# Where TensorE waits for the sums of an MLP's way up before its way down, in a two-layer encoder trunk

### What is the reference?

```python
D_MODEL = 1024; SEQ = 1024; DEPTH = 2; D_FF = 4 * D_MODEL

def squared_relu_mlp(h, w1, w2):
    return jnp.square(jax.nn.relu(h @ w1)) @ w2

for layer in range(DEPTH):
    h = rms_norm(x, mix_norm[layer])
    if layer % 2 == 0:
        x = x + retention_pool_mixer(h, ...)
    else:
        x = x + chunk_attention(h, ...)
    x = x + squared_relu_mlp(rms_norm(x, ffn_norm[layer]), w_ffn_in[layer], w_ffn_out[layer])
return rms_norm(x, final_norm)
```

### What was edited?

The three waits that stood ahead of the whole way down are taken from there. The ones for `c12_made` and `q_read` come again inside the loop, ahead of the second unit (n = 1), which writes banks 2 and 3. The wait for `c21_made` isn't made there at all. The first unit keeps what `col_unit` waits for: its weights (`w_lo`), an earlier read of its banks (`unit_read`), and before each contraction block k the `a_ready` of that block.

```diff
                 if fb == 0:
                     pe.wait_ge(r_ready, 2)
-                pe.wait_ge(c12_made, PAIRS_FB * (fb + 1))
-                pe.wait_ge(q_read, PAIRS_FB * (fb + 1))
-                pe.wait_ge(c21_made, PAIRS_FB * (fb + 1))
                 for n in range(KT):
                     i = 2 * KT * fb + KT + n
+                    if n == 1:
+                        pe.wait_ge(c12_made, PAIRS_FB * (fb + 1))
+                        pe.wait_ge(q_read, PAIRS_FB * (fb + 1))
                     col_unit(U_MLP0 + i, C_MLP0 + KT * fb + n, A_hi, A_lo, first=0,
                              ready=(lambda k, fb=fb: (a_ready, KT * fb + k + 1)) if n == 0 else None)
```

### What did one profiled run look like?

One profiled execution on the slowest core, in us unless ns is written; L12 is line 12 of the kernel. 1 busy time (PEld: TensorE's weight loads), 2 busy tenths in 40 slices (PEclk: granted clock), 3 DMA queues, 4 the chain that ended last, 5 costly groups with the idle time before them and its releaser, 6 DMA issues.

```text
span 983.1 us, 14897 instructions; the slowest of 8 cores (981.2 to 983.1 us)
## 1 busy us (share of the span) xinstructions
PE 966.0 (98%) x6086; PEld 914.4 (93%) x6086; DVE 624.8 (64%) x894; ACT 469.2 (48%) x760; POOL 15.8 (2%) x33
## 2 busy tenths in 40 slices
PE   8999999999999999999999999999999999999997
PEld 7899999999999999999999999999988899988886
DVE  5776677666887446753576446756543465579886
ACT  5612233334568312761267114843333454478985
POOL 0000000010000000000000000000000010000000
PEclk9999999999999999999999999999999999999999
DMA  8511111151123311232023211231174082198995
GB/s 258 170 66 43 59 49 65 65 170 67 44 65 108 108 65 37 92 108 86 22 83 133 77 54 65 67 126 65 43 246 129 22 265 70 60 307 265 341 319 184
DMA packets 32516, 114.74 MB, mean 117 GB/s; under 512 B 3920, under 2 KB 5072, under 8 KB 32320
## 3 DMA queue, kind: packets, MB, share of 16 engines
q1 hardware_dynamic: 29808, 103.30, 32.1%
q0 software_dynamic: 2496, 10.47, 3.6%
q10 hardware_dynamic: 144, 0.02, 0.0%
HBM read 113.25 MB, written 0.52 MB: 116 GB/s over the span
## 4 chain that ended last, share of the span: by engine, by line
PE 98%; issue 1%; DMA 0%; DVE 0%; ACT 0%; SPq 0%; DVEq 0%; ACTq 0%
PE PS L516 41%; PE PS L529 22%; PE PS L686 20%; PE PS L804 5%; PE PS L876 2%; PE PS L521 2%; PE PS L866 1%; PE PS L853 1%; PE PS L851 1%; PE PS L571 1%; DMA M<-x_in 0%; PE PS L598 0%; PE PS L595 0%; PE PS L584 0%; PE PS L554 0%
## 5 line engine op out<-in xcount | busy, mean ns | idle before, releaser
L1003 ACT CAST W_hi<-raw 128x1024 fp32r<-128x1024 f32 x83 | 86.8, 1047 | 146.0 <-PE PS L516 115.4
L516 PE MATMUL PS<-A_hi,W_hi 128*128 128x320 f32 x640 | 146.2, 310 | 6.8 <-issue 6.8
L516 PE MATMUL PS<-A_hi,W_lo 128*128 128x320 f32 x640 | 145.8, 309 | 0.0
L516 PE MATMUL PS<-A_lo,W_hi 128*128 128x320 f32 x640 | 145.8, 309 | 0.0
L1346 DVE TENSOR_TENSOR W_lo<-raw,W_hi 128x1024 fp32r<-128x1024 f32 x83 | 101.3, 1220 | 29.9 <-ACT W_hi L1003 28.8
L516 PEld LDWEIGHTS PS<-A_hi,W_hi 128*128 128x128 f32 x640 | 106.8, 188 | 7.7 <-issue 7.7
L516 PEld LDWEIGHTS PS<-A_lo,W_hi 128*128 128x128 f32 x640 | 107.0, 188 | 0.0
L516 PEld LDWEIGHTS PS<-A_hi,W_lo 128*128 128x128 f32 x640 | 107.0, 188 | 0.0
L1695 DVE TENSOR_TENSOR M<-PS,R 128x640 f32<-128x640 f32 x32 | 26.4, 825 | 105.0 <-PE PS L516 105.0
L686 PE MATMUL PS<-G_lo,W_hi 128*128 128x320 f32 x256 | 79.0, 309 | 0.0
L686 PE MATMUL PS<-G_hi,W_hi 128*128 128x320 f32 x256 | 78.9, 308 | 0.0
(11 more groups left out here) (294 smaller groups left out, 2028.1 us busy)
## 6 DMA issues: line engine op xcount, KB each, us to landing
raw<-weights SPq DMA_DIRECT2D x129, 512.0 KB, 3.6
X<-weights SPq DMA_DIRECT2D x24, 512.0 KB, 11.9
in_g<-weights SPq DMA_DIRECT2D x16, 512.0 KB, 11.8
spare<-weights SPq DMA_DIRECT2D x9, 512.0 KB, 12.1
M<-weights SPq DMA_DIRECT2D x9, 512.0 KB, 12.1
M<-bias_in POOLq DMA_DIRECT2D x13, 320.0 KB, 9.0
X<-x_in SPq DMA_DIRECT2D x8, 320.0 KB, 9.9
X<-x_in POOLq DMA_DIRECT2D x8, 320.0 KB, 8.8
```

The lines of the kernel that those rows point to most:

```text
L516: last = pe.matmul(PS[:, pair_of(c) + half, 0:width], w[:, P * k:P * (k + 1)], x[:, k, first + width * half:first + width * (half + 1)], s ...
L1003: act.copy(w_part(u, 0), landed_at(u)).then_inc(w_hi, 1)
```

### How long did it take before?

| what | value |
|---|---|
| median of 3 runs | 984.54 us (983.83 to 984.98) |
| profiled execution, its own time | 984.89 us |
| its span on the slowest core | 983.1 us (cores: 981.2 to 983.1) |
| TensorE busy (PE) | 966.0 us, 98% |
| VectorE busy (DVE) | 624.8 us, 64% |
| ScalarE busy (ACT) | 469.2 us, 48% |
| granted TensorE clock, all cores | 0.998 to 0.999 |
| DMA | 114.74 MB, 117 GB/s over the span |
| chain that ended last | PE 98%, issue 1% |

### What was expected?

TensorE, busy for 98% of the span, was taken to bound the kernel where the change acts. Holes of 6.77 us plus 4 x 0.16 make 7.4 us; 984.5 - 7.4 = 977.1 us, range 976.2 to 979.0.

### Did it help?

Change in run time: -0.81%.

The changed kernel takes 976.96 us (median of 6 runs, 976.34 to 977.42), against 985.04 us for the kernel before in all of its 6 runs so far. The ratio is 0.9919, 95% interval 0.9907 to 0.9932: faster by 0.8%, that is by 6.7 to 9.2 us.

What follows compares the result with a forecast made beforehand.

Steps and rivals of the forecast that it cites:

- The main mechanism: Just before the first unit of each way down, TensorE's four holes go once the wait for bank 7's read is removed.
- the sum: Over the four ways down: 6.77 us of holes plus 4 x 0.16, 7.4 us in all, taken from 984.5 us.
- 6.77 us of holes: Ahead of the four ways down: TensorE's holes of 1.77, 1.67, 1.66 and 1.67 us vanish.
- the drain of the pipeline: At each way down's start: some 0.16 us gained beyond the hole, so unit 0 starts 1.83 us earlier.
- 1.6 us to spare: First unit's eighth block, third way down: reached at 543.3, low part written by 541.71, so nothing is given back.
- weight splits and transfers moved up with TensorE: In the later units: their weight splits and transfers follow TensorE and move up with it; no separate size given.
- a lower granted clock, for want of pauses: TensorE over the span: 1% less clock would cost 9.8 us, ending at 987 us; given little, chance of slower 0.01.

### Why was the prediction right, and where its terms were off?

The prediction was 977.1 us with a gain of 7.4 us; measured were 976.96 us and a gain of 7.7 us in the traces, 8.1 between the medians. The main mechanism was right. That the time came within 0.2 us is in part luck: the sum started from 984.5 us, where all runs of the kernel before gave 985.04, and took off 7.4 us where the medians differ by 8.1, and these two differences all but cancel.

**The cause.** TensorE stood still four times, 1.66 to 1.77 us by the chain of waits, because it waited for ScalarE to read bank 7 before a unit that writes banks 0 and 1. It was on the end-setting path for 98% of the span, so each hole was a loss in full. With this wait alone put back the kernel took 983.9 us again, with four holes of 1.5 to 1.6 us; for three of them the profile names that read as the releaser. With only the other two waits put back ahead of the way down it stayed at 977.4 us with no hole: the later of those sums was done 0.9 us before the last product's last matmul started.

The hole was longer than the product needed to finish, because ScalarE was busy. These rows of the kernel before, at the third way down, show relu, square and copy of the hidden tile ahead:

```profile
536.16 0.74 ACT L1134 ACTIVATE M<-M 128x640 f32<-128x640 f32 x1 [1.22 <-DVE M L1670]
...
536.93 0.74 ACT L1139 ACTIVATE M<-M 128x640 f32<-128x640 f32 x1
...
537.70 0.73 ACT L1140 CAST A_hi<-M 128x640 fp32r<-128x640 f32 x1
```

The last product's last matmul is booked until 537.30, but ScalarE comes to its bank only at 538.33.

**The size.** The prediction counted 6.77 us of holes and 4 x 0.16 us for the drain of the pipeline, 7.4 us. The stretch that holds all four ways down, from 219.00 to 712.00 us in the kernel before, went from 493.00 to 485.27 us: 7.73 us. The holes and the drain were right: from the last matmul before the hole to the first behind it, 1.98 us became 0.15, that is 1.83 us less, as foreseen. The sum left out one small term: a start after a hole has a slow first step, 0.37 us from the first pair of matmuls to the next (538.97 to 539.34), where it is 0.29 in the changed kernel (532.32 to 532.61). With these 0.08 us it is 0.24 us beside each hole, and 6.77 + 4 x 0.24 = 7.7.

**Nothing came back.** The prediction said that the first unit would meet its last input with 1.6 us to spare, as it contracts the late tile in its eighth place. It has 538.48 - 536.90 = 1.6 us. With this block moved to fifth place, TensorE stalled 1.0 us on VectorE's low part in each of four places, and the kernel took 982.0 us, 5.0 us of the gain lost. With the block first it took 1004.7 us, 2% slower than before the change. So what is won depends on the order in which the first unit asks for its inputs, and not only on the wait that was taken away. From the end of the stretch to VectorE's step L1828 near the end of the kernel both take the same 265.84 us: weight splits and transfers moved up with TensorE.

The wait for bank 7 could go altogether because a later one covers it. ScalarE reads bank 7 before it makes the last hidden tile, and the first unit still waits for this tile (`a_ready`) at its eighth block; the next product that writes bank 7 stands behind that unit in TensorE's program.

**The other side.** The prediction named a lower granted clock, for want of pauses, as the strongest way to a slower kernel. This did not come. The slowest core's granted clock is 1.00 in the whole stretch of the ways up and down of the changed kernel; the means of its cores over the span, 0.996 to 0.999, are found in other runs of the kernel before as well, and its slowest core has its low stretch (0.91) in the first 20 us, far ahead of the change. The clock was low after a pause: behind the holes of 4.6 us of the kernel with the late block first it was 0.50, the lower of its levels, 1.2 GHz of 2.4, for 5.4 us. This agrees with the Trainium skill, "TensorE: Matmul & The Clock Gate", section "What's actually happening": "the default state is throttled, and activity releases the throttle."

**What stays open.** With the wait for bank 7 alone the stretch took 492.43 us, 0.6 us less than with all three waits ahead of the way down. The difference lies behind ScalarE's read. From its end to the first matmul it took 0.20 to 0.21 us with three waits, and 0.05 to 0.06 with one. At the first way down, where one more wait (`r_ready`) stands ahead, it took 0.31 us before and 0.09 with two. So the two waits that were long met cost nothing without that one, and seem to cost this much together with it. The cause stays open: no run tried it. The Trainium skill, "Perfetto Trace Analysis", section "Identifying Dependency Chains", says that an instruction that waits on several engines may have separate instructions with the further conditions inserted ahead of it; no run here shows that this is the cause. It would fit that the profile books the holes as issue where two to four waits stand, and names ScalarE in the three places with one.

### What carries over to other kernels?

A wait belongs in front of the first instruction that touches what it guards, not in front of the stage: for each wait ahead of a stage, look up which bank or tile it protects and which unit first writes it. Before one is dropped altogether, find the later wait that covers it. When such a wait goes, the next limit is the input that comes last, so check in the timeline when it lands and in which place of the contraction it is asked for; here 42 matmuls of other blocks hid 4.6 us. A hole that the chain of waits books as "issue" can still be a semaphore wait: two neighbouring rows of the timeline, the last read of a bank and the first matmul behind it, tell it.

### What did the hardware show that was not expected?

- A pause of TensorE costs more than its length once the clock falls. After a pause of 4.6 us the granted clock was 0.50 for 5.4 us, and the way down lost 2.5 us more (third way down of the slowest core); after the 1.0 us stalls of the kernel with the late block fifth it stayed at 1.00, on all cores.
- Behind one of the short holes of the kernel before the clock fell too. On its core 0, TensorE restarted after a hole of 1.78 us at full clock, and about 1 us later the clock fell to 0.50 for about 3 us; that way down took 58.10 us instead of 56.55. The other 31 holes (eight cores, four ways down each) show nothing of the kind, so it isn't shown that the hole was the cause. The rows of that core, by windows (length, busy us of PE with instructions, then clock, DMA share, GB/s):

```profile
318.00:321.00 3.00, 2.49 (x17) 1.00 0.58 178
321.00:324.00 3.00, 1.74 (x9) 0.85 0.54 175
324.00:327.00 3.00, 3.00 (x15) 0.58 0.00 0
327.00:330.00 3.00, 3.00 (x22) 1.00 0.57 180
```

This core was not the slowest, so the 1.5 us are in none of the sums above.
